# Inverting the 16x16 diagonal blocks of a unit triangular matrix by forward substitution on VectorE instead of three doubling levels on TensorE, with the projections of a turn in another order

**Trace summary.** The page is one execution under the profiler, slowest core; times in us unless marked ns, Lnnn a source line. Parts: engine busy times, 40 slices in busy tenths (PEclk is TensorE's granted clock), DMA queues, the critical chain, the costliest instruction groups (busy, mean ns, idle before and its releaser), DMA issues. The chain is left out here.

```text
span 2416.5 us, 37410 instructions
## 1 busy us (share of the span) xinstructions
PE 2153.3 (89%) x11546; PEld 1749.1 (72%) x11546; DVE 1531.0 (63%) x2561; ACT 1135.2 (47%) x1829; POOL 380.2 (16%) x364
## 2 busy tenths in 40 slices
PE   5999999999979999999999599956999999999940
PEld 4887888878858878878788388845777776676630
DVE  5574666646665746666466366775777767666647
ACT  5454444444454444444444322313666655555546
POOL 0201102011002011020010000002333322232210
PEclk9999999999989999999999799977999999999975
DMA  3101101011021011010110444425999999999959
GB/s 111 42 27 44 37 18 53 18 41 39 22 90 39 27 36 38 24 45 27 36 44 9 169 161 144 148 104 228 361 368 357 359 371 359 357 356 348 346 222 369
DMA packets 96412, 362.33 MB, mean 150 GB/s; under 512 B 18480, under 2 KB 34992, under 8 KB 71728
## 3 DMA queue, kind: packets, MB, share of 16 engines
q1 hardware_dynamic: 68656, 293.59, 33.5%
q0 software_dynamic: 20736, 41.99, 4.5%
q10 hardware_dynamic: 6912, 25.17, 2.6%
HBM read 327.12 MB, written 67.11 MB: 163 GB/s over the span
## 5 line engine op out<-in xcount | busy, mean ns | idle before, releaser
L907 PE MATMUL ps<-hT_hi,W_hi 128*128 128x512 f32 x1024 | 417.5, 408 | 15.1 <-issue 15.1
L909 PE MATMUL ps<-hT_hi,W_lo 128*128 128x512 f32 x1024 | 403.4, 394 | 3.3 <-issue 3.2
L908 PE MATMUL ps<-hT_lo,W_hi 128*128 128x512 f32 x1024 | 401.8, 392 | 0.0
L1761 DVE TENSOR_TENSOR e_w_lo<-e_wgu,e_w_hi 128x1024 fp32r<-128x1024 f32 x192 | 229.6, 1222 | 143.8 <-ACT e_w_hi L1707 137.5
L1707 ACT ACTIVATE e_w_hi<-e_wgu 128x1024 fp32r<-128x1024 f32 x192 | 197.2, 1056 | 192.2 <-DMA e_wgu<-in_w_up 122.6
L1824 PE MATMUL e_gu<-e_w_hi,e_x_hi 128*128 128x512 f32 x512 | 227.8, 445 | 9.0 <-DVE e_x_lo L1768 9.0
L907 PEld LDWEIGHTS ps<-hT_hi,W_hi 128*128 128x128 f32 x1024 | 194.6, 190 | 53.6 <-issue 20.0
L909 PEld LDWEIGHTS ps<-hT_hi,W_lo 128*128 128x128 f32 x1024 | 193.8, 189 | 47.7 <-issue 6.6
L908 PEld LDWEIGHTS ps<-hT_lo,W_hi 128*128 128x128 f32 x1024 | 194.9, 190 | 34.2
L1826 PE MATMUL e_gu<-e_w_hi,e_x_lo 128*128 128x512 f32 x512 | 202.6, 396 | 0.0
L1825 PE MATMUL e_gu<-e_w_lo,e_x_hi 128*128 128x512 f32 x512 | 201.4, 393 | 0.0
(11 more groups left out here) (366 smaller groups left out, 4330.4 us busy)
## 6 DMA issues: line engine op xcount, KB each, us to landing
e_wgu<-in_w_gate SPq DMA_DIRECT2D x48, 1024.0 KB, 9.1
e_wgu<-in_w_up SPq DMA_DIRECT2D x48, 1024.0 KB, 20.9
e_wd<-in_w_down SPq DMA_DIRECT2D x48, 1024.0 KB, 15.8
W<-in_w_proj SPq DMA_DIRECT2D x65, 512.0 KB, 3.6
k_wgu<-in_w_gate SPq DMA_DIRECT2D x16, 1024.0 KB, 8.9
k_wgu<-in_w_up SPq DMA_DIRECT2D x16, 1024.0 KB, 20.8
k_wd<-in_w_down SPq DMA_DIRECT2D x16, 1024.0 KB, 15.5
c_y<-tmp_y SPq DMA_DIRECT2D x16, 1024.0 KB, 14.9
```

What stands on the lines that cost most here:

```text
L907: mm(out, l_hi, r_hi, start=(k == 0), stop=False)
L908: mm(out, l_hi, r_lo, start=False, stop=False)
L909: return mm(out, l_lo, r_hi, start=False, stop=(k == KD - 1))
L1761: V.tensor_tensor(by_gate(part_of(w_lo, q)), raw_part(i, q), by_gate(part_of(w_hi, q)).bitcast(F32), ALU.subtract).then_inc(E["wlo"], 1)
```

**Timings so far.**

| | before |
|---|---|
| time, median of 3 | 2415.83 us (2412.49 to 2416.3) |
| profiled execution, its own time | 2418.17 us |
| span of the profile | 2416.5 us |
| TensorE matmul busy | 2153.3 us (89%) |
| VectorE busy | 1531.0 us (63%) |
| ScalarE busy | 1135.2 us (47%) |
| one turn (365 us to 521 us of the span) | 156 us: TensorE busy 148.7, VectorE 93.0, ScalarE 69.8 |

**Reference program.**

```python
def gated_deltanet_mixer(q, k, v, a, b_logit, a_log, dt_bias):
    ...
    kk = jnp.einsum('nbhtk,nbhsk->nbhts', kc, kc)
    a_mat = jnp.where(strict, bc[..., :, None] * kk * dec, 0.0)
    rhs = jnp.concatenate([kc * (bc * jnp.exp(gc))[..., None], vc * bc[..., None]], axis=-1)
    sol = lax.linalg.triangular_solve(a_mat, rhs, left_side=True, lower=True, unit_diagonal=True)
    w_c, u_c = sol[..., :GDN_HEAD_K], sol[..., GDN_HEAD_K:]
    ...
    def step(state, inp):
        qg_n, qk_n, w_n, u_n, kdec_n, gend_n = inp
        v_new = u_n - jnp.einsum('bhck,bhkv->bhcv', w_n, state)
        o = jnp.einsum('bhck,bhkv->bhcv', qg_n, state) + jnp.einsum('bhts,bhsv->bhtv', qk_n, v_new)
        state = gend_n[..., None, None] * state + jnp.einsum('bhck,bhcv->bhkv', kdec_n, v_new)
        return state, o
```

**Change tried.** The inverses of the 16x16 diagonal blocks are no longer made by levels 0 to 2 of `solve`. Once the matrices `AT_` are complete (`at`), eight DMAs write their diagonal blocks to DRAM (`diag`), and eight more read them back, each block row of partitions getting a copy of its blocks in all 16 partitions (`B_`, 8 KB in each of the 128 partitions). VectorE then does a forward substitution in 15 steps, each one multiply and one reduction that depend on each other (`XM`, `XC`), spreads the result under a mask to `Y_`, and transposes it to `X_`. Levels 3 to 5 stay as they were.

The weight blocks come in another order: the projection Z moves from third place to behind QK, ahead of `solve(3)`; VF, Gq, Gk and Gv each come earlier. KK moves ahead of OH, the second half of Gv and NH. On VectorE the three convolution taps of v and the silu of Z move behind KK and around the substitution, and `split(7)` moves from before the solve to between the merges of levels 3 and 4. On ScalarE `split(8)` moves from behind `solve_out(4)` to ahead of it. On SyncE's queue the load of the next turn's first block (which `split(8)` needs) waits for `split(7)`, as before, now also behind the sixteen new DMAs.

```diff
+BLK = 16
+WEIGHT_ORDER = (0, 1, 3, 4, 5, 6, 2, 7)
...
-    jobs = pair("F", "Q", "Z") + level(0) + level(1) + pair("VF") + level(2) + level(3) + pair("V")
-    jobs += pair("Gq", "KL", "AF", "DS", "Gk", "GR")
-    jobs += [(("OH", g), 6 + g) for g in range(NG)] + [(("Gv", 0), None)]
-    jobs += pair("NH", "KT") + [(("Gv", 1), 7)] + pair("KK")
+    jobs = pair("F", "Q", "VF") + level(0) + level(1) + pair("Gq") + level(2) + level(3) + pair("V")
+    jobs += pair("Gk", "KL", "GR", "AF", "DS") + [(("Gv", 0), None)] + pair("KT", "KK")
+    jobs += [(("OH", g), 6 + g) for g in range(NG)] + [(("Gv", 1), None)] + pair("NH")
     jobs += [(("QK", g), 6 + g) for g in range(NG)]
-    for l in range(5):
-        jobs += solve(l)
-    jobs += pair("VT") + solve(5) + pair("WT")
+    jobs += pair("Z") + solve(3) + pair("VT") + solve(4) + solve(5) + pair("WT")
...
-                sp.dma_start(W[:], a["w_proj"][bass.ds(head, 1), :, b].rearrange("h p k c -> p (h k) c"))\
+                sp.dma_start(W[:], a["w_proj"][bass.ds(head, 1), :, WEIGHT_ORDER[b]].rearrange("h p k c -> p (h k) c"))\
...
+                    t.wait("at", NG)
+                    t.hold()
+                    for b in range(P // BLK):
+                        sp.dma_start(a["diag"][b].rearrange("(c k i) -> k c i", k=BLK, i=BLK),
+                                     c4(AT_[b * BLK:(b + 1) * BLK])[:, :, b * BLK:(b + 1) * BLK])\
+                            .then_inc(S.sem["diagw"], 16)
+                    t.wait("diagw", 16 * (P // BLK))
+                    t.hold()
+                    for b in range(P // BLK):
+                        sp.dma_start(B_[b * BLK:(b + 1) * BLK], a["diag"][b].partition_broadcast(BLK))\
+                            .then_inc(S.sem["diagr"], 16)
                     t.wait("wlo", 8)
                     t.hold()
...
-                    project_out("Z", "thZ", H["lf"], ACT.Tanh, scale=0.5)
+                    project_out("VF", "vf", H["lf"])
...
-                    project_out("VF", "vf", H["lf"])
+                    project_out("Gq", "rawq", raw["q"], off=HALO)
+                    first_tap(0)
                     split(5)
                     project_out("V", "v", H["v"])
-                    project_out("Gq", "rawq", raw["q"], off=HALO)
-                    first_tap(0)
-                    project_out("KL", "klt", KLT)
-                    split(6)
                     t.wait("conv", 3)
                     t.done(A(tmp["q"], conv["q"], ACT.Tanh, scale=0.5), "thc")
                     project_out("Gk", "rawk", raw["k"], off=HALO)
                     first_tap(1)
+                    project_out("KL", "klt", KLT)
...
-                    split(7)
+                    split(6)
...
-                    for l in range(4):
-                        solve_out(l)
+                    split(7)
                     t.wait("conv", 9)
                     t.done(A(tmp["v"], conv["v"], ACT.Tanh, scale=0.5), "thc")
+                    project_out("Z", "thZ", H["lf"], ACT.Tanh, scale=0.5)
+                    solve_out(3)
+                    split(8)
                     solve_out(4)
-                    split(8)
                     solve_out(5)
...
+                    t.done(V.memset(Y_[:], 0.0), "eye")
...
+                    for g in range(NG):
+                        t.wait("pKT", g + 1)
+                        kt = c4(bank_at[("KT", g)][:])
+                        t.done(V.tensor_tensor(c4(gs(RK, g)), kt, per_chunk(GC[:, KEG], g), ALU.mult), "rk")
+                        t.done(V.tensor_tensor(c4(gs(KDEC, g)), kt, per_chunk(GC[:, KKD], g), ALU.mult), "kdec")
+                    for j in range(1, TAPS):
+                        conv_tap(2, j)
+                    t.wait("diagr", 16 * P // BLK)
+                    bv = B_[:].rearrange("p (c n) -> p c n", c=NC)
+                    t.done(V.memset(bv[:, :, 0:BLK * BLK:BLK + 1], 1.0), "ones")
+                    t.wait("ones", 1)
+                    t.wait("xc", 1)
+                    for i in range(1, BLK):
+                        if i > 1:
+                            t.wait("sr", i - 1)
+                        t.done(V.tensor_tensor(XM[:, :, 0:i + 1], XC[:, :, 0:i + 1], bv[:, :, i:(i + 1) * BLK:BLK],
+                                               ALU.mult), "sm")
+                        t.wait("sm", i)
+                        t.done(V.tensor_reduce(XC[:, :, i], XM[:, :, 0:i + 1], AX.X, ALU.add), "sr")
+                    t.wait("sr", BLK - 1)
+                    t.wait("eye", 1)
+                    mk = msk[:, M_BLK:M_BLK + P].rearrange("p (b i) -> p b i", i=BLK).unsqueeze(1)\
+                        .to_broadcast([P, CPG, P // BLK, BLK])
+                    for g in range(NG):
                         t.hold()
-                        t.done(merge(V, Y_, g, 0, True, half_data(gs(AT_, g), 1, True)), "xy")
+                        t.done(V.copy_predicated(gs(Y_, g).rearrange("p (c b i) -> p c b i", c=CPG, i=BLK), mk,
+                                                 XC[:, g * CPG:(g + 1) * CPG].unsqueeze(2)
+                                                 .to_broadcast([P, CPG, P // BLK, BLK])), "xy")
                         t.wait("xy", g + 1)
...
-                    for l in range(6):
-                        solve_merge(l)
-                        if l < 3:
-                            conv_tap(2, l + 1)
-                        if l == 3:
-                            conv_silu(2)
-                            t.hold()
-                            for i, n_ in enumerate("qkv"):
-                                V.tensor_copy(HALOS[:, bass.ds(head, 1), i, :].rearrange("p h n -> p (h n)"),
-                                              raw[n_][:, HALF:HALF + HALO])
-                        if l == 4:
-                            split(8)
-                            for g in range(NG):
-                                t.wait("pVT", g + 1)
-                                t.wait("khr", 1)
-                                t.done(V.tensor_tensor(c4(gs(RV, g)), c4(bank_at[("VT", g)][:]),
-                                                       per_chunk(KN[:, K_HR], g), ALU.mult), "rv")
-                            for g in range(NG):
-                                t.wait("pQK", g + 1)
-                                t.done(V.tensor_tensor(gs(QKD, g), bank_at[("QK", g)][:], gs(DECT, g), ALU.mult), "qkd")
+                    conv_silu(2)
+                    for g in range(NG):
+                        silu(g, "zh", H["zh"], H["lf"], "Z")
+                    solve_merge(3)
+                    for g in range(NG):
+                        t.wait("pQK", g + 1)
+                        t.done(V.tensor_tensor(gs(QKD, g), bank_at[("QK", g)][:], gs(DECT, g), ALU.mult), "qkd")
+                    split(7)
+                    solve_merge(4)
+                    t.hold()
+                    for i, n_ in enumerate("qkv"):
+                        V.tensor_copy(HALOS[:, bass.ds(head, 1), i, :].rearrange("p h n -> p (h n)"),
+                                      raw[n_][:, HALF:HALF + HALO])
+                    for g in range(NG):
+                        t.wait("pVT", g + 1)
+                        t.wait("khr", 1)
+                        t.done(V.tensor_tensor(c4(gs(RV, g)), c4(bank_at[("VT", g)][:]),
+                                               per_chunk(KN[:, K_HR], g), ALU.mult), "rv")
+                    solve_merge(5)
+                    split(8)
                     for c in range(NC):
...
-                    for b, (n_, free) in enumerate((("F", "thF"), ("Q", "qhat"), ("Z", "zh"))):
+                    for b, (n_, free) in enumerate((("F", "thF"), ("Q", "qhat"), ("VF", "vf"))):
...
-                        project(3, "VF", g, "vf")
+                        project(3, "Gq", g, "rawq")
...
-                        project(4, "Gq", g, "rawq")
+                        project(4, "Gk", g, "rawk")
...
-                    products("AF", "att", H["m1"], H["m0"], stage="pA", at=8)
-                    products("DS", "hs", KLT, H["v"], need="klt", per=CPG)
-                    for g in range(NG):
-                        project(5, "Gk", g, "rawk")
...
+                    t.wait("MF", 2)
+                    products("AF", "att", H["m1"], H["m0"], stage="pA", at=8)
+                    products("DS", "hs", KLT, H["v"], need="klt", per=CPG)
+                    project(5, "Gv", 0, "rawv")
+                    t.wait("c2", 2)
+                    turned("KT", "kdec", conv["k"])
+                    products("KK", "at", conv["k"], conv["k"])
...
-                    project(6, "Gv", 0, "rawv")
...
+                    project(5, "Gv", 1, "rawv")
...
-                    t.wait("c2", 2)
-                    turned("KT", "kdec", conv["k"])
-                    project(6, "Gv", 1, "rawv")
-                    products("KK", "at", conv["k"], conv["k"])
                     products("QK", "qkd", conv["k"], conv["q"])
-                    for l in range(5):
```

(93 more changed lines are left out.)

**Outcome.** Change in run time: +3.5%.

| | before | after |
|---|---|---|
| time, median | 2416.07 us (2412.49 to 2421.4, 4 runs) | 2501.18 us (2494.73 to 2503.97, 4 runs) |
| profiled execution, its own time | 2418.17 us | 2494.73 us |
| span of the profile | 2416.5 us | 2493.1 us |
| TensorE matmul busy | 2153.3 us | 2127.4 us |
| VectorE busy | 1531.0 us | 1527.3 us |

The kernel is slower: ratio 1.0347, 95% interval 1.0318 to 1.0375. A turn is measured here from one copy of the state `SG` to `SALL` to the next. It is 9.7 us longer, and there are eight turns: 78 of the 85 us.

A forecast was written before the change was run, and what follows sets the result against it. TensorE was taken to bound the turns; 11.1 us removed against 11.5 of waits and 1 of slow matmuls gave +1.4 us a turn, 2427 us. Predicted 2426 us, between 2388 and 2455; slower 0.55, faster 0.33, within 0.2% 0.12.

The forecast's parts named there:

- three levels less: In the solve on TensorE: 11.1 us of work removed a turn, 89 us over eight turns, the upper bound of the gain.
- The chain from the finished product KK to the first transposed inverse: Ahead of level 3: 29.5 us against about 24 us of other TensorE work, so TensorE idles about 5.5 us.
- The 30 small operations: Substitution on VectorE: 30 dependent operations estimated at 0.27 us each, 8 us.
- The trip through DRAM: Diagonal blocks written and read back ahead of the substitution: estimated at 10 us, from 3.6 us for 512 KB.
- VectorE's `split(7)`: Level 4: it delays the next first block's load and ScalarE's copy; TensorE waits about 6 us more.
- perhaps 1 us more: Matmuls behind the two longer gaps run slow, costing perhaps 1 us a turn beyond the waits' 11.5 us.
- one short stretch behind a gap of 1.44 us: Solve before the change: matmuls behind this gap took 3.21 us against 2.01, the basis for the slow-clock price.
- the forecast +1.4 us: Net per turn: 11.5 us of waits and 1 us of slow matmuls against 11.1 us removed; +11 us in all.

**Why the prediction missed the size of the loss.**

The main cause of the measured outcome: the change takes 11.1 us of work a turn from TensorE and puts two idle waits of 6.7 us each in its place, and the slow clock that the waits bring costs 8.1 us more. In microseconds of a mean turn:

| step | us a turn | from |
|---|---|---|
| three levels removed (11.1), and 2.0 that are not assigned | -13.1 | turn of 156.4 before, 143.3 with neither wait |
| idle wait ahead of level 3 | +6.7 | timeline |
| idle wait in the middle of level 4 | +6.7 | timeline |
| slow clock behind the waits | +8.1 | turn of 166.1 changed, 158.0 with TensorE kept busy in both waits |
| rest, 0.65 of it at level 3 (below) | +1.3 | 158.0 - 143.3 - 13.4 |
| sum | +9.7 | 166.1 - 156.4 |

Point by point, each forecast first:

- TensorE bounds the turn, so three levels less are worth 11.1 us, and at most that: right in the main. With both waits taken away a turn took 143.3 us against 156.4, which is 2.0 us past that bound.
- The chain from the finished product KK to the first transposed inverse was put at 29.5 us against 24 us of other work for TensorE, a wait of 5.5: nearly right. In one turn read from the trace KK ended at 462.0, the first transposed group was there at 492.2, TensorE's other work ended at 485.5: 30.2 against 23.5, a wait of 6.7. The 30 small operations took 8.7 us (481.92 to 490.6) where 8 had been estimated. The trip through DRAM was put at 10 us and took 14.8 (466.2 to 481.0), sixteen issues of some 0.4 us each being some 7 of them. It lay under the three convolution taps of v, which ended at 481.7, and so cost nothing, by a margin of 0.7 us: with 14 of the 15 substitution steps left out and all DMAs kept, the wait ahead of level 3 was gone.
- VectorE's `split(7)`, the low part of the turn's last weight block, now stands behind level 3's merges, the load of the next turn's first block waits for it, and ScalarE's copy of that block stands ahead of its emptying of level 4's product: put at 6 us, measured 6.7. With only that copy moved behind the emptying of levels 4 and 5 the kernel took 2396.44 us, 0.9906 of the kernel before.
- Both waits together cost "perhaps 1 us more" in clock: this is the step that failed. It was sized from one short stretch behind a gap of 1.44 us, and taken as if a longer gap cost about the same. That stretch was no measure of it: behind the same gap the same product was slow in two of the eight turns before the change (3.21 and 2.81 us) and took 2.01 us in the other six. The clock cost 8.1 us a turn. In the turn read above it was 0.75 in the 8.4 us between the waits and 0.51 in the 20 us behind the second, where TensorE was busy for 17.6 us, nearly all at its lower level of 1.2 GHz; only from 527.5 on was it 1.00 again. With products that nobody reads run during both waits, the clock was 1.00 over a whole turn and the kernel took 2435.06 us instead of 2501.18. Within the changed kernel, one turn with the same two waits but a clock of 0.95 took 160.7 us, its neighbour at 0.90 took 167.2.

With the clock's 8 us in the sum instead of 1, and 13.4 for the waits instead of 11.5, the forecast +1.4 us becomes +10.3, near the measured 9.7. (The forecast's own sum gave 2427 us, its last line says 2426.) The direction was right and the range was not: its upper end of 2455 us had room for longer waits, but none for a clock that pays for them twice.

The Trainium skill, "TensorE: Matmul & The Clock Gate", section "HAM oscillation — how this bites in real kernels", describes this pattern for another kernel: idle waits between bursts of matmuls send the engine to its lower clock, so that every burst starts slow, and the penalty is half of the slow time. By that rule the 17.57 us in which TensorE was busy behind the second wait, at a clock of 0.51, hold some 8.8 us of penalty and the 8.44 us between the waits, at 0.75, some 2.1, an estimate of 10.9 us in all by that rule of the Trainium skill. That the waits bring the fall agrees with the runs; the size is above the 8.1 us measured by filling both waits, and the measurement decides. The order of the two series of DMAs is as "DMA: Bandwidth & Descriptors" of the Trainium skill, section "Two DMAs through the same engine are not ordered", asks for: the issuing engine waits on the first one's semaphore. Here that put 1.2 us between the end of the first series of issues (469.90) and the start of the second (471.06), off the path by the 0.7 us above.

Taken one at a time, against the turn of 143.3 us with neither, the wait ahead of level 3 alone made a turn of 154.2 us and the one in level 4 a turn of 154.7: 6.7 us of wait each, and 4.2 and 4.7 us beyond it. That is 8.9 us together, beside 9.3 with both in place, so the two add up as far as the turns tell, which differ by some 6 us among themselves in one execution. The turn with neither wait and the one with the second alone come from one execution each. Of the 1.3 us of rest, 0.65 stand at level 3: with the waits filled, its second product started 2.43 us after its first (478.02 to 480.45), with a gap of 0.30 us for the second group's inverse, and 1.78 us after it with neither wait (439.96 to 441.74). The other 0.65 us and the 2.0 us beyond the three levels stay open. VectorE is idle for 9.17 us ahead of the taps of v. Placing the taps behind the substitution was not tried, and would bring the substitution forward by 0.7 us at most as long as the blocks land at 481.0; the trip through DRAM would have to become shorter too.

**What to carry to other kernels.**

Price an idle wait of a bounding TensorE as its length plus the slow clock behind it; here 13.4 us of waits a turn cost 21.5. Before a slow stretch is used as a price, look for it in every turn: the one used here was there in two turns of eight. When work is reordered, walk through every engine's own order for a copy or a split that now stands behind a transfer and ahead of an evacuation: one line in ScalarE's order was worth 105 us here (2501.18 to 2396.44). And a chain of small dependent operations is free only as long as the bounding engine has more other work than the chain is long, in this kernel 23.5 us against 30.2.

**What the runs showed of the hardware.**

The granted clock fell within each wait (0.80 and 0.69 over the two) and then stayed low much longer than the wait: behind the second 6.7 us wait it was 0.51 for 20 us in which TensorE was 88% busy. How long it stays low differs from turn to turn of one execution. The product with the inverse, which stands behind a gap of 1.44 us and level 5, was slow (3.78 us and not 2.05) in six of eight turns with both waits, in four with the second alone, in two with the first alone, where level 4 had run at full pace in between, in one with neither, and in none with both filled. So long waits make such a stretch likelier, and it can come without one; what decides in a single turn is not shown. Filling the waits with unread products restored the full clock (1.00 over one turn, where it had been 0.90) and paid for itself: 56 products more per turn, 66 us less in all. And a DMA issue held the queue for much the same time whatever it moved: 0.43 us for a write of 8 KB in 128 pieces of 64 B, 0.42 for a read of 128 KB, 0.33 for a load of 512 KB (medians). Eight of the small writes, 64 KB, took 3.66 us to issue, as long as a load of 512 KB takes from issue to landing.
